# Side work of VectorE moved into the first two levels of a mixer round

**Trace summary.** How to read it: one execution, slowest core, us unless ns; L and a number is a source line. 1 busy time by engine, 2 the same in 40 slices (tenths; PEclk the granted TensorE clock), 3 DMA queues, 4 the chain that set the end, 5 groups by cost and what they waited for, 6 DMA issues and landing times. The chain is left out here.

```text
span 3040.1 us, 43195 instructions
## 1 busy us (share of the span) xinstructions
PE 2817.8 (93%) x17315; PEld 2164.0 (71%) x17315; DVE 1619.0 (53%) x2108; ACT 1100.3 (36%) x1431; POOL 167.5 (6%) x209
## 2 busy tenths in 40 slices
PE   6899888899899999999968998888979999999997
PEld 1488655577777777777857886555768888888885
DVE  0465555545555555555545755555455555555554
ACT  0344322233533333333424442222344444444442
POOL 1000012210000000000010002111000000000000
PEclk9999988899999999999989998888989999999998
DMA  9765666654477667766534555666635555555552
GB/s 362 257 186 153 211 224 228 229 175 162 141 235 236 233 230 238 236 235 214 186 103 139 164 153 196 224 227 226 209 111 190 191 188 187 190 191 187 187 190 87
DMA packets 317277, 601.09 MB, mean 198 GB/s; under 512 B 23184, under 2 KB 29288, under 8 KB 316584
## 3 DMA queue, kind: packets, MB, share of 16 engines
q1 hardware_dynamic: 309488, 592.90, 58.8%
q10 hardware_dynamic: 7608, 5.60, 0.6%
HBM read 595.28 MB, written 3.15 MB: 197 GB/s over the span
## 5 line engine op out<-in xcount | busy, mean ns | idle before, releaser
L1746 DVE TENSOR_TENSOR loW<-rawW,hiW 128x1024 fp32r<-128x1024 f32 x484 | 593.3, 1226 | 629.1 <-ACT hiW L644 628.9
L836 PE MATMUL bank<-hiW,actH 128*128 128x512 f32 (+1 forms) x2304 | 901.1, 391 | 2.2 <-DVE loW L1429 2.0
L836 PE MATMUL bank<-hiW,actL 128*128 128x512 f32 (+1 forms) x2304 | 891.8, 387 | 0.0
L836 PE MATMUL bank<-loW,actH 128*128 128x512 f32 (+1 forms) x2304 | 891.6, 387 | 0.0
L644 ACT ACTIVATE hiW<-rawW 128x1024 fp32r<-128x1024 f32 x484 | 513.3, 1061 | 842.9 <-PE bank L836 821.0
L836 PEld LDWEIGHTS bank<-hiW,actH 128*128 128x128 f32 x2304 | 434.4, 189 | 111.5 <-issue 21.1
L836 PEld LDWEIGHTS bank<-hiW,actL 128*128 128x128 f32 x2304 | 433.9, 188 | 88.6
L836 PEld LDWEIGHTS bank<-loW,actH 128*128 128x128 f32 x2304 | 434.4, 189 | 86.6 <-issue 1.0
L836 PE MATMUL bank<-rawW,csR 128*32 128x512 f32 x1536 | 271.9, 642 | 30.1 <-DMA rawW<-in_w_ada 29.6
L836 PE MATMUL bank<-hiW,ffH 128*128 128x512 f32 x704 | 282.5, 401 | 2.9 <-ACT ffH L634 2.9
L836 PE MATMUL bank<-loW,ffH 128*128 128x512 f32 x704 | 280.6, 399 | 0.0
(11 more groups left out here) (254 smaller groups left out, 2265.3 us busy)
## 6 DMA issues: line engine op xcount, KB each, us to landing
rawW<-in_w_ada SPq DMA_DIRECT2D x384, 512.0 KB, 6.2
rawW<-in_w_gate SPq DMA_DIRECT2D x176, 512.0 KB, 3.5
rawW<-in_w_up SPq DMA_DIRECT2D x176, 512.0 KB, 3.5
rawW<-in_w_down SPq DMA_DIRECT2D x176, 512.0 KB, 3.5
rawW<-in_w_in SPq DMA_DIRECT2D x144, 512.0 KB, 3.5
rawW<-in_w_out SPq DMA_DIRECT2D x64, 512.0 KB, 3.5
rawW<-in_w_in SPq DMA_DIRECT2D x16, 160.0 KB, 2.3
x<-in_x_prompt SPq DMA_DIRECT2D x1, 1024.0 KB, 7.4
```

Of the source, the lines that this page charges most:

```text
L836: return pe.matmul(out, a, b, start=start, stop=stop, skip_group_check=True)
L1746: TT(loW[:, slot], rawW[:, slot], hiW[:, i % LEAD].bitcast(F32), ALU.subtract).then_inc(lo_ready, 1)
```

**Old kernel.**

| what | before |
|---|---|
| time, median of 3 | 3040.62 us |
| span of the profiled execution | 3040.1 us |
| TensorE (PE) busy | 2817.8 us, 93% |
| VectorE (DVE) busy | 1619.0 us, 53% |
| ScalarE (ACT) busy | 1100.3 us, 36% |
| GpSimd (POOL) busy | 167.5 us, 6% |
| mean granted clock of TensorE | 0.957 |
| DMA, mean | 198 GB/s |

**Computes.**

```python
def rwkv_mixer(u, s0, P, l):
    ...
    for d in range(2):
        w = -jax.nn.softplus(-(f('rwkv_w0')[d] + jnp.tanh(xw) @ f('rwkv_w_up')[d])) - 0.5
        decay = jnp.exp(-jnp.exp(w))
        a = jax.nn.sigmoid(f('rwkv_a0')[d] + xa @ f('rwkv_a_up')[d])
        kd = hs(k * (1.0 + (a - 1.0) * f('rwkv_k_a')))
        yd, Sd = rwkv_scan(rh, hs(decay), kd, vh, kk, hs(a), s0[:, d], reverse=(d == 1))
        ys.append(yd)
        bonuses.append(jnp.sum(rh * kd * r_k, axis=-1, keepdims=True) * vh)
        states.append(Sd)
    y = ys[0] + ys[1]
    mean = jnp.mean(y, axis=-1, keepdims=True)
    var = jnp.mean(jnp.square(y - mean), axis=-1, keepdims=True)
    yn = ((y - mean) * lax.rsqrt(var + GN_EPS)).reshape(b, n, D_RWKV) * f('rwkv_ln_g') + f('rwkv_ln_b')
    out = (yn + (bonuses[0] + bonuses[1]).reshape(b, n, D_RWKV)) * g
    return out.astype(dt), jnp.stack(states, axis=1)
```

**Change tried.** VectorE's sum `nrm` and `ksq` move ahead of the masking of AE and BF. The end-state products, the bonus product and the copy of a finished row tile move behind VectorE's X additions of the first level; the low part of the mixed activations and the product with v move behind those of the second. On TensorE the bonus sums and the end-state transposes move from before or within the first level to within the second; the sums go to bank 6 instead of bank 3 and wait for ScalarE's copy of it; the wait for the product with v moves to the product that writes bank 6 next. ScalarE's copy of the transposes moves to the second level, and its first U copy waits for the end-state products.

```diff
# ScalarE, levels()
                                     act.wait_ge(lv_U, n + (2 * w + d + 3))
+                                    if first and d == 0:
+                                        act.wait_ge(rw_bg, it + 1)
...
-                            if w == 0 and first:
+                            if w == 1 and first:
                                 act.wait_ge(rw_bgT, it + 1)
# TensorE
                     e.then_inc(rw_R, 1)
-                    pe.wait_ge(rw_bo, it + 1)
-                    mm(bank[3][:, 0:256], blk1, flat(nrm[:])).then_inc(rw_bon, 1)
-
-                    pe.wait_ge(rw_bv, it + 1)
                     settle(pe)
...
-                            if w == 0 and first:
+                            if w == 1 and first:
                                 pe.wait_ge(rw_bg, it + 1)
                                 pe.wait_ge(rr_v, it * 4 + 2)
...
                                 e.then_inc(rw_bgT, 1)
+                                pe.wait_ge(rw_bo, it + 1)
+                                pe.wait_ge(rw_Rs, it + 1)
+                                mm(bank[6][:, 0:256], blk1, flat(nrm[:])).then_inc(rw_bon, 1)
...
                             pe.wait_ge(rw_S1s, it + 1)
+                            pe.wait_ge(rw_bv, it + 1)
# VectorE
                     e.then_inc(rw_S0s, 1)
+                    R.mark(TT(nrm[:], kd[:, 0], kd[:, 1], ALU.add))
+                    R.mark(TS(ksq[:], r_, dyn(col, f + COL_RK, 1), None, ALU.mult))
+                    R.sync()
...
-                    part = bass.ds(f * 3, 3)
-                    dve.wait_ge(mix_hi, it + 1)
-                    TT(actL[:, part], mixF[:, part], actH[:, part].bitcast(F32), ALU.subtract)
-                    R.mark(TT(nrm[:], kd[:, 0], kd[:, 1], ALU.add))
-                    R.step(TS(ksq[:], r_, dyn(col, f + COL_RK, 1), None, ALU.mult))
-                    TT(nrm[:], nrm[:], ksq[:], ALU.mult).then_inc(rw_bo, 1)
-                    for d, end in ((0, E1[:, 0, 0, 128:129]), (1, E2[:, 1, 0, 0:1])):
-                        TS(bg0[:, d, 0], be[:, d, 0], end, None, ALU.mult)
-                        e = TS(bg0[:, d, 1], ga[:, d, 0], end, None, ALU.mult)
-                    e.then_inc(rw_bg, 1)
-                    dve.wait_ge(rw_bon, it + 1)
-                    TT(flat(nrm[:]), bank[3][:, 0:256], flat(v_), ALU.mult).then_inc(rw_bv, 1)
-                    tile_done(qa + 2)
-                    dve.tensor_copy(rows3[:, 1], bank[7][:]).then_inc(rr_v, 1)
+                    def end_state():
+                        for d, end in ((0, E1[:, 0, 0, 128:129]), (1, E2[:, 1, 0, 0:1])):
+                            TS(bg0[:, d, 0], be[:, d, 0], end, None, ALU.mult)
+                            e = TS(bg0[:, d, 1], ga[:, d, 0], end, None, ALU.mult)
+                        e.then_inc(rw_bg, 1)
+                    def bonus():
+                        TT(nrm[:], nrm[:], ksq[:], ALU.mult).then_inc(rw_bo, 1)
+                    def mixed_low():
+                        part = bass.ds(f * 3, 3)
+                        dve.wait_ge(mix_hi, it + 1)
+                        TT(actL[:, part], mixF[:, part], actH[:, part].bitcast(F32), ALU.subtract)
...
+                            if w == 0 and first:
+                                end_state()
+                                bonus()
+                                tile_done(qa + 2)
+                                dve.tensor_copy(rows3[:, 1], bank[7][:]).then_inc(rr_v, 1)
+                            if w == 1 and first:
+                                mixed_low()
+                                dve.wait_ge(rw_bon, it + 1)
+                                TT(flat(nrm[:]), bank[6][:, 0:256], flat(v_), ALU.mult).then_inc(rw_bv, 1)
```

**Predicted.** TensorE was taken to set the pace of the triangular levels. Removing two waits and moving work gave 1.9 us a round, 15 us over eight (4 or 26 by clock); 12 us was taken as likeliest, so 3029 us, between 3014 and 3041.

**Outcome.** The edit saved 0.58% of the run time.

| what | before | after |
|---|---|---|
| time, median of 5 runs | 3035.86 us | 3020.20 us |
| ratio after to before | | 0.9942, 95% interval 0.9925 to 0.9958 |
| span of the profiled execution | 3040.1 us | 3015.6 us |
| TensorE busy | 2817.8 us | 2805.6 us |
| VectorE busy | 1619.0 us | 1603.9 us |

The change saved 0.58% by the ratio of all runs, some 17 us; the medians of the table lie 15.7 us apart. The two profiled executions lie 24.5 us apart, more than the medians: the one of before was near the top of its runs, the one of after near the bottom.

The account below looks back on a forecast made before the run.

Parts of the forecast that it names:

- The first U product starts some 2.3 us earlier: Start of the first triangular level: without TensorE's two waits, the first U product starts near 383.75, not 386.08.
- The bonus sums and transposes cost 1.15 us together: TensorE behind the second level: both take 1.15 us together there, against 1.22 and 1.09 us at a clock of 0.50.
- VectorE loses nothing: VectorE around the levels: nrm and ksq fit into 1.85 us of idling, the rest goes where it idled 4.95 us.
- The sum of 12 us: Whole kernel, eight rounds: likeliest gain 12 us, among clock outcomes worth 4, 15 and 26 us in all.
- The first case: R products to end of second level: half clock lasts to 392.60 as before, gaining some 0.5 us a round, 4 in all.
- The case of 1.9: R products to end of second level: clock recovers at the second level, 13.2 us becomes about 11.3, 15 us over eight rounds.
- The best case: R products to end of second level: shorter idle lets the clock recover sooner, gaining about 3.2 us a round, 26 in all.
- The other side: Second level: TensorE stays at half clock throughout, costing some 3 us a round against 1.9 gained, about 3049 us; slower: chance 0.11.
- The gain carries on: Next round: it starts from VectorE's chain, which ends earlier with the levels, so the 1.9 us a round should carry on.

**Why the prediction was right, and where its sum was not.**

The prediction gave 3029 us, 12 us less than the 3040.62 of its table, by taking two waits of TensorE out of the way to the first level; measured were 3035.86 us before and 3020.20 after, and the ratio of all runs makes the gain some 17 us.

**The main cause.** TensorE no longer halts between the R products, its last work ahead of the triangular levels, and the U products, the first of the first level. Before, it waited in the first round 0.48 us for VectorE's nrm and 0.76 us for the product with v, with the bonus sums between; over all eight rounds of the trace these waits add up to 9.1 us (1.5 and 7.6). With the bonus sums and their product put back there alone, the ratio to the kernel before rose from 0.9942 to 0.9986; with TensorE's part of the change alone, and VectorE's work in its old place, it was 0.9940. So TensorE's order made the gain, and VectorE's order as such made none that these runs resolve.

**The gain has two parts, order and clock.** Take as stretch the time from VectorE's last mask (AE, BF) to its first X addition of the third level. It took 18.5 to 18.7 us before and 17.5 to 17.6 after where the granted clock averaged 0.72 or 0.73 and 0.71: 1.0 us of order, about 8 us in eight rounds, near the 9.1 us of the waits. At a clock of 1.00 the old order, seen in runs with throw-away products added (products that nobody reads, there to keep TensorE busy), took 15.6 us and the new one 13.2: 2.4 us. In a single round the clock can be worth more: the new order takes 17.54 us at 0.71 and 13.18 at 1.00, so 10.2 us at half clock (twice 0.29 of 17.54) cost 4.4, some 0.43 us each. By the same reckoning the eight stretches spent 92 us at half clock before and 44 after in the profiled executions, which is worth some 20 of their 28.4 us. Those executions lie further apart than the medians, so the clock's share of the 17 us that were measured is smaller. The granted clock of every run gives an estimate of it: on average 0.958 in 18 runs of the kernel before and 0.962 in the five of the changed one, which makes 256 and 232 us at half clock, and 24 us at 0.43 are some 10 us. With the 9 us of the waits that is 19, beside 17 measured; so each part made about half, as an estimate.

The Trainium skill, "TensorE: Matmul & The Clock Gate", section "HAM oscillation — how this bites in real kernels", prices time at the throttled clock at half of it; by that page, as an estimate, the 48 us less would be worth 24 us. The trace has 0.43 where the page has 0.5, and the measured figure is the one used here.

**That the halts cost clock is shown, not argued.** Partly filling the two halts of the kernel before with throw-away products, with nothing removed, made it faster (0.9965, interval 0.9952 to 0.9978). The halts did not start the loss in most rounds: in seven of eight before, the clock fell within the R products already, and the halts came while it was low. They kept it low: before, four rounds had 13.6 us at half clock in the stretch, after none had more than some 10.2. Where three throw-away products a round in earlier waits kept the clock up as far as the levels, the halts also made it fall. The old order took 3031.89 us with them: in four of its rounds the bonus sums still ran at full clock (0.70 us), and behind halts such as 0.46 and 1.62 us the U products ran at half (1.97 us against 1.15). The new order, without halts, took 2997.24 us, and seven of eight rounds kept their clock throughout. The two parts together give this distance too: 14.3 us of halts in the old order, and 48 us less at half clock by the runs' granted clocks (0.966 and 0.974), at 0.43 some 20.5 us, make 34.8 us as an estimate; 34.7 were measured. The Trainium skill says of the clock, in "What's actually happening" of the same page, that "the default state is throttled, and activity releases the throttle"; the trace agrees: with the halts partly filled the eight stretches had 68 us at half clock instead of 92.

**Point by point.**

- *The first U product starts some 2.3 us earlier.* Right, even a little more in the first round: it came 5.5 us behind the end of the masks before (380.57 to 386.08) and 2.4 us behind it in the changed kernel (381.58 to 384.01). Over the eight rounds it was 5.3 to 5.5 before and 2.4 to 3.9 after.
- *The bonus sums and transposes cost 1.15 us together behind the second level, at full clock.* Right: 0.66 and 0.60 us, overlapping, 1.0 us from the start of the first to the next work. Their old place was not what was dear, though: with the transposes, and the VectorE work they need, back in their old place the ratio stayed at 0.994.
- *VectorE loses nothing by working earlier and later.* Right; nor did it need the room it was given: with its work in the old place the ratio was 0.9940.
- *The sum of 12 us, from three cases of the clock: 0.5 us a round if the half clock lasts as before, 1.9 if it ends at the second level, 3.2 if it ends sooner.* This is the term that was mis-sized. The first case measured 1.0 us, and it was half of the rounds. The case of 1.9, on which the sum rested, was none of them: in those four rounds the half clock lasted into the second level, in three through most of it, and in one more it ended ahead of it. The best case measured 5 to 6 us, in three rounds, because there the clock did not fall at all behind the masks; the prediction only had it come back sooner. The mixture gave 17 us, within the range of 3014 to 3041 us; that rounds far below and far above the middle case came out near its sum is in part luck. The terms as named (2.3 us of earlier start and 1.09 of transposes gone, 1.15 added) also make 2.2 us a round, not 1.9.
- *The other side: the clock stays at half through the second level because the transposes no longer precede it, 3 us a round lost.* It did stay at half in four of eight rounds, through most of the second level in three of them, and these were still 1.0 us shorter than rounds with as much half clock before. The cost was counted against a kernel whose second level is fast; before, four rounds of eight had 13.5 to 13.7 us at half clock (such as twice 0.35 of 19.62), most of their second level among it. Nor was the transposes' place the reason: with them back in the first level, seven of eight rounds still had some 10 us at half.
- *The gain carries on.* Mostly: 28.4 us less in the eight stretches, 24.5 less over the span.

**What stays open.** Which rounds keep their clock behind the masks differs between rounds with the same instructions and the same wait of 1.8 us ahead of them, and no run here shows what decides it. It probably differs between executions too: the twelve runs with the bonus put back spread from 3022.17 to 3046.11 us, with mean granted clocks of 0.962 to 0.954. Only one execution of each kernel was traced, so the count of such rounds has no interval, and the split of the gain into order and clock is an estimate.

**What to carry to other kernels.**

Price a short halt of TensorE twice: as time on the chain, and as what it may do to the clock of everything that follows; look at the granted clock ahead of the halt and behind it, not at the mean: here the clock was often down before the halt came. When an operation stands between two dependent stages and neither needs its result, let the engine that sets the pace run straight into the next stage and put the operation where the other engine's answer is long there. A cheap test for the second price is to fill the halt with throw-away products: if the kernel gets faster, the halt cost clock. Filling waits further ahead helps less when the next engine is then only waited for longer.

**What the runs showed of the hardware that was not expected.**

Three throw-away products a round brought the changed kernel from a ratio of 0.9942 to 0.9864, some 24 us, and the kernel before only to 0.9975. In the first, seven of eight rounds kept the full clock; in the second, with halts of 0.4 to 1.6 us behind the added work, one of eight did. VectorE's sum of 128x256 took 0.96 us at its old place, beside GpSimd's work on the masked products, and 0.41 us ahead of the masks, where GpSimd was idle; GpSimd's two masked products took 2.21 us beside it and 1.41 without it. The Trainium skill, "GPSIMD Engine Reference", section "1. Specifications", lists GpSimd's SBUF interfaces as shared with VectorE, with contention when VectorE's instruction has two SBUF inputs, as this sum has; the trace agrees in direction.
